# Residual rows kept on chip through the experts, with a two-deep ring for the down weights

### Which function is being tuned?

```python
def moe_ffn(x2d, w_router, router_bias, w_exp_gu, w_exp_down, w_sh_gu, w_sh_down):
    ...                                  # top 8 of 64 experts per token, weights w
    def expert_block(args):
        tok, e = args
        return swiglu(x_pad[tok], w_exp_gu[e], w_exp_down[e])   # (1024,512) then (256,1024)
    ...
    return routed + swiglu(x2d, w_sh_gu, w_sh_down)

ff = moe_ffn(x.reshape(B * S, D), ...).reshape(B, S, D)
x = layer_norm_2(DEEPNORM_ALPHA * x + ff, ln3_g[l], ln3_b[l])
```

### Which lines change?

The HBM table `rest` is gone: its store by GpSimd and its load by SyncE. `row_rest` stays where it is, in columns 4096 to 8191, until the final sum, and so the down weights have two buffers in place of four. The down load of expert e is issued when `m_down(e-2)` is done, right behind the gate-up load of expert e+3. Rank 6 is loaded to the first gate-up buffer, where `rest` was loaded.

```diff
-        wdn, wdn_lo = zip(*[carve_r(2 * D) for _ in range(4)])
+        wdn, wdn_lo = zip(*[carve_r(2 * D) for _ in range(2)])
+        top[0] = 8 * D
...
-        rest_rows = rows4(wgu[0])
+        rest_rows = rows4(arena[:, 4 * D:8 * D])
         rank_rows = [rows4(r) for r in (
             wgu[1][:, :], wgu[2][:, :], flat(hT), wgu[3], start_of(moe_top, 4 * D), start_of(10 * D, 4 * D),
-            start_of(2 * D, 4 * D), start_of(moe_top + SLOT, 4 * D))]
+            wgu[0], start_of(moe_top + SLOT, 4 * D))]
...
             expert_gu(3, 3)
-            sp.wait_ge(tok_out, SINCE["tok_out"] + 16 * 2 * TC)
-            for e in range(2, 4):
-                expert_down(e, e)
...
             with sp.Fori(0, NE // 4 - 2) as i:
                 for k in range(4):
                     expert_gu(4 * i + 5 + k, (k + 1) % 4, 4 * i + 2 + k)
-                    expert_down(4 * i + 4 + k, k, 4 * i + 1 + k)
-            for e in range(NE - 4, NE):
-                if e + 1 < NE:
-                    expert_gu(e + 1, (e + 1) % 4, e - 2)
-                expert_down(e, e % 4, e - 3)
+                    expert_down(4 * i + 2 + k, k % 2, 4 * i + 1 + k)
+            for e in range(NE - 6, NE):
+                if e + 3 < NE:
+                    expert_gu(e + 3, (e + 3) % 4, e)
+                expert_down(e, e % 2, e - 1)
...
-            def load_rest():
-                sp.dma_start(rest_rows, rest.rearrange("(c p) d -> p c d", p=P)).then_inc(first_ranks, 16)
...
             with sp.Else():
-                sp.wait_ge(moe["gu"], NE - 3)
-                load_rest()
                 sp.wait_ge(moe["gu"], NE - 2)
                 all_added(NE - 8)
                 load_rank(0, early_ranks[0])
...
-            for c in range(TC):
-                pool.wait_ge(tile_evac, RES_TILES + 2 * c + 2)
-                G.dma_start(rest[c * P:(c + 1) * P, :], row_rest[c]).then_inc(tok_out, 16)
             m_gather(2, 0, 2)
...
-                    m_down(e - 1, (k + 1) % 2, (k - 1) % 4)
+                    m_down(e - 1, (k + 1) % 2, (k + 1) % 2)
...
-                m_dhi(e, k % 2, k % 4, loads(0) * 16)
+                m_dhi(e, k % 2, k % 2, 16 * (e // 2 + 1 if fixed else i * (RING // 2) + (RING // 2 + k // 2 + 1)))
...
-                m_dlo(e, k % 2, k % 4)
+                m_dlo(e, k % 2, k % 2)
...
-            dve.wait_ge(first_ranks, 16 * (4 + 1))
+            dve.wait_ge(first_ranks, 16 * 4)
+            dve.wait_ge(tile_evac, RES_TILES + 8)
```

More of the change, by code:

```diff
@@ L552, in build @@
         xtab = nc.dram_tensor("xtab", (NTOK, D), F32).ap()
-        rest = nc.dram_tensor("rest", (NTOK, D), F32).ap()
         ytab = nc.dram_tensor("ytab", (TOPK * NTOK, D), F32).ap()
@@ L577, in build @@
         wg_ready = [sem(f"wg_ready{b}") for b in range(4)]
-        wd_ready = [sem(f"wd_ready{b}") for b in range(4)]
+        wd_ready = [sem(f"wd_ready{b}") for b in range(2)]
         moe = {k: sem(f"moe_{k}") for k in (
@@ L2033, in _ @@
             m_actturn(NE - 1)
-            m_down(NE - 1, 1, 3)
+            m_down(NE - 1, 1, 1)
             crowded = pe.value_load(cnti[0:1, 0:1])
@@ L2705, in m_step @@
                 fixed = isinstance(e, int)
-                loads = lambda j: (e + j) // 4 + 1 if fixed else i * (RING // 4) + (RING // 4 + (k + j) // 4 + 1)
+                loads = (e + 1) // 4 + 1 if fixed else i * (RING // 4) + (RING // 4 + (k + 1) // 4 + 1)
                 if not fixed or e + 1 < NE:
                     m_xhi(e + 1, (k + 1) % 2)
-                    m_ghi(e + 1, (k + 1) % 2, (k + 1) % 4, loads(1) * 48)
+                    m_ghi(e + 1, (k + 1) % 2, (k + 1) % 4, loads * 48)
                 m_silu(e, k % 2)
-                m_dhi(e, k % 2, k % 4, loads(0) * 16)
+                m_dhi(e, k % 2, k % 2, 16 * (e // 2 + 1 if fixed else i * (RING // 2) + (RING // 2 + k // 2 + 1)))
                 if not fixed or e >= 1:
@@ L2733, in _ @@
                         m_ghi(n, 0, 0, NE * 48 * bb + 48 * e + 48 * (NE // 4 + 1))
-                        m_dhi(n, 0, 0, NE * 16 * bb + 16 * e + 16 * (NE // 4 + 1))
+                        m_dhi(n, 0, 0, NE * 16 * bb + 16 * e + 16 * (NE // 2 + 1))
                         m_xhi(n, 0)
```

### Where does the old version spend its time?

One profiled execution on the slowest core, in us unless ns is written; L12 is line 12 of the kernel. 1 busy time (PEld: TensorE's weight loads), 2 busy tenths in 40 slices (PEclk: granted clock), 3 DMA queues, 4 the chain that ended last, 5 costly groups with the idle time before them and its releaser, 6 DMA issues.

```text
span 2803.3 us, 36382 instructions
## 1 busy us (share of the span) xinstructions
PE 2686.7 (96%) x12549; PEld 2060.9 (74%) x12549; DVE 1994.1 (71%) x3046; ACT 1391.4 (50%) x2137; POOL 231.1 (8%) x207
## 2 busy tenths in 40 slices
PE   8999999999999999999999989999999999999996
PEld 7877877888887877888877756685567777777762
DVE  4788754777638976778448556464569999999996
ACT  4767552223325554222333334454358777777772
POOL 0000000000000000000004300000013222222210
PEclk9999999999999999999999999999999999999998
DMA  3222223222332132322343552322279999999996
GB/s 111 73 60 67 91 70 108 88 95 90 83 83 90 61 35 70 109 92 81 83 133 113 123 105 61 105 91 95 105 261 348 345 346 347 348 342 345 346 357 255
DMA packets 317024, 435.12 MB, mean 155 GB/s; under 512 B 45291, under 2 KB 198963, under 8 KB 316659
## 3 DMA queue, kind: packets, MB, share of 16 engines
q1 hardware_dynamic: 299155, 395.61, 43.5%
q0 software_dynamic: 17760, 38.06, 4.5%
HBM read 416.33 MB, written 42.43 MB: 164 GB/s over the span
## 4 chain that ended last, share of the span: by engine, by line
PE 68%; SPq 18%; DVE 6%; issue 3%; DMA 2%; ACT 2%; DVEq 0%; ACTq 0%
PE tp L1278 40%; SPq L951 13%; SPq L958 4%; PE tp L1234 4%; PE tp L1385 2%; PE tp L1387 2%; PE tp L1386 2%; PE tp L1326 2%; PE tp L1789 1%; DMA sq<-ytab 1%; PE mp L1580 1%; PE mp L1579 1%; PE mp L1581 1%; PE tp L1973 1%; PE tp L1972 1%
## 5 line engine op out<-in xcount | busy, mean ns | idle before, releaser
L1278 PE MATMUL tp<-sq_r,arena_r 128*128 128x512 f32 x1056 | 419.6, 397 | 3.5 <-DVE uT_r L2799 3.5
L1278 PE MATMUL tp<-sq_r,wring_r 128*128 128x512 f32 x1056 | 419.0, 397 | 0.0
L1278 PE MATMUL tp<-uT_r,arena_r 128*128 128x512 f32 x1056 | 418.1, 396 | 0.0
L1278 PEld LDWEIGHTS tp<-sq_r,arena_r 128*128 128x128 f32 x1056 | 199.0, 188 | 55.1 <-issue 5.6
L1278 PEld LDWEIGHTS tp<-uT_r,arena_r 128*128 128x128 f32 x1056 | 199.1, 189 | 48.9 <-issue 1.4
L1278 PEld LDWEIGHTS tp<-sq_r,wring_r 128*128 128x128 f32 x1056 | 199.2, 189 | 45.4
L2771 DVE TENSOR_TENSOR wring_r<-wring,arena_r 128x2048 fp32r<-128x2048 f32 x82 | 187.2, 2322 | 56.6 <-ACT arena_r L2100 56.4
L1278 PE MATMUL tp<-arena_r,wring_r 128*128 128x512 f32 x564 | 223.6, 396 | 0.0
L2348 ACT ACTIVATE arena<-arena 128x512 f32<-128x512 f32 x44 | 27.8, 632 | 298.2 <-DVE arena L2857 298.1
L2100 ACT ACTIVATE arena_r<-wring 128x2048 fp32r<-128x2048 f32 x82 | 152.4, 1905 | 43.5 <-DVE arena L2961 11.8
L3661 DVE TENSOR_TENSOR arena_r<-arena,arena_r 128x1024 fp32r<-128x1024 f32 x128 | 150.6, 1219 | 0.5 <-ACT arena_r L2685 0.5
(11 more groups left out here) (585 smaller groups left out, 6211.4 us busy)
## 6 DMA issues: line engine op xcount, KB each, us to landing
arena<-in_w_exp_down SPq DMA_DIRECT2D x64, 1024.0 KB, 16.8
wring<-in_w_exp_gu SPq DMA_DIRECT2D x64, 768.0 KB, 10.6
uT<-in_w_exp_gu SPq DMA_DIRECT2D x32, 768.0 KB, 10.9
sq<-in_w_exp_gu SPq DMA_DIRECT2D x32, 768.0 KB, 10.4
wring<-in_f_up_w SPq DMA_DIRECT2D x22, 1024.0 KB, 5.2
wring<-in_f_up_w SPq DMA_DIRECT2D x44, 512.0 KB, 6.6
wring<-in_w_exp_gu SPq DMA_DIRECT2D x32, 512.0 KB, 16.6
wring<-in_f_down_w SPq DMA_DIRECT2D x32, 448.0 KB, 5.6
```

The source lines that it names most:

```text
L1278: ins = nc.tensor.matmul(b[:], parts[wp][:, kk, m * P:(m + 1) * P], xparts[xp][:, kk, :], start=n_k == 0 and q == 0, stop=n_k == k - 1 and ...
```

### How long did it take before?

| | us |
|---|---|
| median of 3 runs | 2806.28 |
| profiled execution, its own time | 2805.09 |
| its span in the trace | 2803.3 |
| PE busy (share of the span) | 2686.7 (96%) |
| DVE busy | 1994.1 (71%) |
| ACT busy | 1391.4 (50%) |
| TensorE clock granted, mean | 0.989 |

### Did it help?

| | before | after |
|---|---|---|
| median of 5 runs each, us | 2808.78 | 2822.92 |
| lowest to highest, us | 2805.63 to 2811.08 | 2820.49 to 2825.09 |
| profiled execution, its own time, us | 2805.09 | 2825.05 |
| its span, us | 2803.3 | 2823.3 |
| granted TensorE clock, mean | 0.989 | 0.984 |

What follows compares the result with a forecast made beforehand. The prediction took the expert stage as bound by its transfers. It summed +3 us at the end and +1 in the loop, the removed 12 us mostly returning as idle DMA, to 2810 us, 8 in 10 between 2796 and 2834.

Steps and rivals of the forecast that it cites:

- What bounds the stage: Expert stage: bound by its transfers, DMA full at share 1.00 and 342 GB/s, PE busy 93.3 of 100 us.
- What the change removes, 12 us: Residual's 2.1 MB of stores and 2.1 MB of loads: some 12 us of full DMA, most coming back as idle DMA.
- The start: Start of the experts: down loads 2 and 3 no longer fill the time until the first products, about 6 us of gaps.
- the forecast's gaps: Start of the experts: about 6 us of idle DMA until the first products are done.
- The loop: Expert loop: down load fits narrowly, queue shorter but filled; 0.02 to 0.05 us an expert, 1 to 3 us.
- The 9 us: Down load in the loop: 6 us of gate-up weights ahead of it and 3 us of its own.
- The forecast's rival: Loop: short queue runs dry or VectorE waits for down weights, 0.5 us on 62 experts, 31 us, 2837 us; no own chance.
- The end: After down 61 near 2729: last weights, ranks and scatters take about 46 us, ending at 2775, some 3 us later.

Runs made afterwards that it cites:

- the three other kernels that lost 14 us or more: Kernel before with late issue alone, 1.0073; same with down loads 2 and 3 ahead, 1.0068; changed kernel with gate-up loads one expert later, 1.0051.

### Why the forecast had the direction but a fifth of the loss

The forecast was 2810 us, some 4 us more than before, within 0.2%; measured were 2822.92 us and a ratio of 1.0062, 17 us, inside the range of 2796 to 2834 and on its slower side. The direction was no strong call: slower by over 0.2% had a chance of 0.39, and the 4 us were 3 at the end and 1 in the loop, with nothing for the start, where over half of the loss arose.

**The main cause is the lead of the down loads.** With four buffers and the residual still going through HBM, the later issue alone (when the product two experts back is done, behind a 2 MB gate-up load) made the kernel slower by a factor of 1.0073, 2826.03 against 2805.32 us. Issued three experts back, the same loads cost nothing that can be told from zero (1.0004, at most 4 us). With two buffers and the down load put ahead of the gate-up load in the queue, the changed kernel took 2806.64 us, ratio 1.0006: so the order of the two loads was worth 16 of the 17 us. By the Trainium skill, "DMA: Bandwidth & Descriptors", section "Queues, rings and completion order", on each DMA engine the descriptors of a ring are consumed in ring order. The traces agree: with the gate-up load in front its last piece landed 9.5 us after its issue, behind the down load 16.1 us. That the residual's new place costs nothing of its own was not measured alone. How the late loads turn into time is shown only in part. PE waited for as long as 3.3 us at a stretch, and after such waits its clock was halved for a few us, 15.4 us withheld in all; how much of the 17 us runs through that was not isolated.

**What bounds the stage: right.** The forecast took the stage as bound by its transfers. Before, the DMA was full (share 1.00, 346 GB/s over 590 us). After, it was no longer quite full in the loop (0.96, 339 GB/s), and ACT waited for down weights, 131.9 us in 54 waits, with DVE and PE behind it. That total is not the loss: with the loads issued three experts back it was 136.9 us, at no measured loss.

**What the change removes, 12 us: right, and for the most part not gained.** Leaving out store and load of the residual in the kernel before gave 2793.33 against 2805.32 us, 12.0 us (9 to 17). With the late issue the same removal moved the ratio from 1.0073 to 1.0062, 3 us, uncertain by some 8 us. In the traces it was 3.5 us (from the first down load to the end 824.6 us, with the residual through HBM 828.1), all at the end, where the DMA is full with the ranks. Even with the down load put first, the changed kernel stays 13 us above the 2793.33 us. The forecast had said that most of the 12 us would come back as idle DMA, and it did: 7 GB/s less over 590 us of the loop is 4.1 MB, 12 us, and from 2730 to 2750 us the DMA ran at 135 and 119 GB/s where it had run at over 410.

**The start: about the forecast's gaps, but the wrong mechanism and half the size.** Forecast were 6 us of idle DMA, because down loads 2 and 3 come later, and these were set off against the traffic saved. Idle there was, 286 and 252 GB/s over 20 us where it had been 386 and 367, which is about 6 us. But with both down loads ahead of the loop, the late issue and the DMA full at 364 and 368 GB/s, expert 10 was still 11.3 us late (12.6 us in the changed kernel). In the kernel before, the first ten experts took 9.9 us each, with PE busy for 99.6 of the 100 us from 2100 to 2200, and from there to expert 57 each took 10.7 us: they ran on weights loaded ahead. With the late issue alone, and even with two more down loads ahead, the first ten took 11.2 us each, in the changed kernel 11.0: the down weights are late from the start, and the gate-up weights loaded ahead bring no time. The step that failed was to count idle DMA there and not the wait of an expert for its load.

**The loop: right mechanism, mis-sized.** The forecast saw that the down load fits narrowly, with 6 us of gate-up weights ahead of it and 3 us of its own against 7.6 us and a few more, and allowed 0.02 to 0.05 us an expert, 1 to 3 us. The 9 us were 11.3 us (median, up to 15.5). Between experts 10 and 57 the lag grew from 12.6 to 21.6 us, 9.0 us or 0.19 us an expert; over the 62 steps from expert 0 to 62 it grew by 17.0 us, 0.27 each. The forecast's rival, a queue that runs dry at 0.5 us an expert, was the case that came, at about half its price. The forecast took the budget as a mean. The traces show uneven steps (scatters from 12.9 to 9.4 us apart by turns near expert 30, where before they were 10.4 to 10.8 apart) and waits of ACT up to 5.9 us. The uneven steps alone do not make the loss: with the down load first they were 11.8 and 9.6 us by turns there, and from expert 10 to 57 each expert took 10.65 us on average, as before. What goes with the loss in these traces is the longest wait of ACT, 5.9 us in the changed kernel and 6.2 to 7.2 in the three other kernels that lost 14 us or more, against 4.4 with the down load first and 4.1 with the loads three experts back.

**The end: right.** Forecast were 46 us from the issue of down load 63 to the last rank, and an end some 3 us later for it. The load was issued at 2749.6 us, and the DMA stayed full until about 2797 us at some 410 GB/s, 47 us. From the last gate-up product to the end of the span it took 67.8 us, before 66.1.

The Trainium skill, "Trainium Kernel Development and Optimization", section "Best Practices", advises to double-buffer so that transfers and compute overlap. The down weights are double-buffered in the changed kernel, and that was not enough here: at two deep the load took 11.3 us to land, more than the 10.7 us of an expert, and ACT waited for it in 54 of 64 experts. The measurement decides that this stream wanted a lead of three experts; with a place at the head of the queue two lost only 2 us (at most 5) against the kernel before, but 13 us against that kernel without the residual's traffic.

### What carries over to other kernels?

When transfers bound a loop, size a buffer ring by the time from issue to landing in the full queue, not by that of the bare transfer: here 17 us for 1 MB whose own transfer takes 3 (estimated from 346 GB/s). If buffers are short, issue the load with the least lead first; the order of two issues was worth about as much as the 4.2 MB of traffic for whose sake the ring was shortened, 16 against 12 us. Before counting removed bytes as time, ask whether the queue will still be full when they are gone.

### What did the runs show of the hardware that was not expected?

A wait of PE in the loop also took its clock down. In one-microsecond windows of the kernel after (PE busy first, granted clock third from the end):

```profile
2165.00:2166.00 1.00, 0.15 (x2) 0.06 (x1) 1.00 (x2) 0.88 (x2) 0.00 (x0) 1.00 1.04 391
2166.00:2167.00 1.00, 0.00 (x0) 0.00 (x0) 1.00 (x2) 1.00 (x2) 0.00 (x0) 1.00 1.06 406
2167.00:2168.00 1.00, 0.00 (x0) 0.00 (x0) 1.00 (x2) 1.00 (x3) 0.00 (x0) 0.87 1.11 348
2168.00:2169.00 1.00, 0.76 (x3) 0.70 (x4) 1.00 (x2) 0.32 (x2) 0.00 (x0) 0.50 1.02 287
```

PE stood still for 3 us, and the granted clock fell to 0.50, that is to 1.2 GHz, for between 3 and 4 us; products in the chain took 0.43 us each and then 0.24 again. Summed over the 600 such windows from 2100 to 2700 us, 15.4 us of clock were withheld in 8 such falls (one less the granted clock, added up), none in the kernel before, 8.5 us in 5 falls with the down load put first and 5.1 us in 3 falls with the down loads issued three experts back, where no time was lost. The longest wait of PE for DVE in that stretch was 1.1 us before, 2.1 us in each of these two kernels, and 3.3 us in the changed one. So part of the 20 us may run through the clock, but it follows from the waits, and the kernel that lost no time shows that it is not added to the time one for one; how much was not isolated.

The issue of a load by SyncE takes as long as the queue makes it. A down load was issued in 2.34 us (median) before, and such issues, with those of the gate-up loads, were 80% of the chain of waits from 2100 to 2700 us; after, the same instruction took 0.37 us. "SyncE busy" in that chain was a full queue, not a slow issuer.

The DMA share is no measure of the rate: the ranks, in rows of 4 KB, were loaded at about 410 GB/s at a share of 1.03, the experts' loop of the kernel before ran at 346 GB/s at 1.00.
